# Splitting and gathering rows by TensorE products in a two-block transformer kernel, with the first norm's vectors, the last tiles' turn and the last expert's sums reordered

### What does this kernel compute?

```python
# first block, its opening statement; half a dozen SwiGLUs like it follow
h = h + 0.5 * swiglu(rmsnorm(h, ffn_pre_norm[0]), wg, wu, wd)     # d_ff = 2816
...
# second block, the odd layer's end and the last norm
h = rms_norm(x, norm_ffn) * (1 + sc_f) + sh_f
x = x + g_f * moe_swiglu(h, ...)
out = rms_norm(x, final_norm)

def moe_swiglu(h, router_w, router_b, w_gate, w_up, w_down):      # 8 experts, top 2, d_ff 1408
    logits = h @ router_w + router_b
    top_vals, top_idx = top_k(logits, 2)
    gates = softmax(top_vals)
    combine = sum(one_hot(top_idx) * gates)
    return sum(combine[:, e] * swiglu_2(h, w_gate[e], w_up[e], w_down[e]) for e in range(8))
```

### What was edited?

The first norm's gain has a semaphore of its own and is turned alone; the other vectors are turned in the middle of the first tile, and the first weight block is prepared after four of the eight chunks of the first norm. In each dense FFN the turn of the last tile moves between the two token halves of the down product before it, with buffers of its own for the hidden parts (`HH_END`, `HL_END`). At the router the normed rows are split into high and low parts, gathered by fp32r products with the one-hot matrix, and scaled and shifted after the gather; the rows for the scatter are scaled after the one-hot matrix is made. The two rows of scale and shift are copied out before the square sums. The last place's sums are no longer stored: they are split, brought to their tokens by fp32r products with a turned one-hot matrix, and added; the four gathers come before the last place's end and read zeros where a token's row is of the last place. Cut to its core:

```diff
-        AROW, BROW = XG[:, 0, :], XG[:, 1, :]
-        HOT = SG
+        AROW, BROW = RAWA[:, 0:D], RAWA[:, D:2 * D]
+        ROWS_H = [VH[1][:, 4 * t:4 * t + 4, :].rearrange("p c s -> p (c s)") for t in range(TT)]
+        ROWS_L = [VL[1][:, 4 * t:4 * t + 4, :].rearrange("p c s -> p (c s)") for t in range(TT)]
...
+            pool.wait_ge(ys_zero, 16)
             for t in range(TT):
-                pool.wait_ge(y_written[t], 16 * sum(t < n for n in CHUNKS))
+                pool.wait_ge(y_written[t], 16 * sum(t < n for n in CHUNKS[:-1]))
+            pool.wait_ge(v_turned, ROUNDS[E])
...
+                    to = HH if i < count - 1 else HH_END
+                    nc.scalar.copy(to[:, 0:w], SB[:, 0:w]).then_inc(ht_hi, 1)
...
+                              ).then_inc(in_gain if src == "ffn_pre_norm" else in_vec, 16)
...
-            act.wait_ge(vec_ready, 2)
-            nc.scalar.activation(CS[:, :], vec("c"), ACT.Silu).then_inc(c_ready, 1)
-            high(N_FFN0, vec("ffn_pre"))
-            for c in range(RING):
-                prep(c)
+            act.wait_ge(vec_ready, 1)
+            high(N_FFN0, vec("ffn_pre"), chunks=range(0, 4))
+            prep(0)
+            high(N_FFN0, vec("ffn_pre"), chunks=range(4, DC))
+            prep(1)
+            prep(2)
...
             square_sum(N_FFN0, 1)
+            act.wait_ge(vec_ready, 3)
+            nc.scalar.activation(CS[:, :], vec("c"), ACT.Silu).then_inc(c_ready, 1)
...
+            gathered_row(3, AROW, (GB, UB))
             square_sum(N_OFFN, 0)
+            gathered_row(4, BROW, (MB, SB))
             square_sum(N_OFFN, 1)
             second_rows(N_OFFN)
+            def rows_high_part(t):
+                act.wait_ge((xr_first, xr_second)[t], SCALED[N_OFFN] + 1)
+                nc.scalar.copy(ROWS_H[t], XR[:, t, :]).then_inc(rows_h, 1)
+            rows_high_part(0)
...
-            for k, (row, banks) in enumerate(((AROW, (GB, UB)), (BROW, (MB, SB)))):
-                act.wait_ge(row_mm, 4 + k)
-                nc.scalar.copy(row[:, 0:512], banks[0][:, :])
-                nc.scalar.copy(row[:, 512:], banks[1][:, :]).then_inc(row_done, 1)
-            act.wait_ge(row_mm, 6)
+            rows_high_part(1)
             act.wait_ge(x_ready, 2 * X_FFN4 + 2)
-            nc.scalar.copy(ROWS[1][:, 0:512], GB[:, :])
-            nc.scalar.copy(ROWS[1][:, 512:], UB[:, :]).then_inc(row_done, 1)
+            gathered_row(5, ROWS[1], (GB, UB))
...
-                nc.scalar.copy(VH[0][:, 2 * cp:2 * cp + 2, :], two(ACC[:, 512 * cp:512 * cp + 512])).then_inc(v_hi, 1)
+                for c in (2 * cp, 2 * cp + 1):
+                    ins = nc.scalar.activation(VH[0][:, c, :], ACC[:, c * S:(c + 1) * S], ACT.Identity,
+                                               bias=MOD[:, 72 + c:73 + c], scale=ADA[:, c:c + 1])
+                ins.then_inc(v_hi, 1)
...
+                if j == NE - 3:
+                    for t in range(TT):
+                        act.wait_ge(y_gathered[2 * t], 16)
+                        nc.scalar.activation(XR[:, t, :], XG[:, t, :], ACT.Copy, scale=GATE[:, t, 2:3]).then_inc(y_first, 1)
...
-            place_out(E - 1)
-            for t in range(TT):
-                act.wait_ge(y_gathered[2 * t], 16)
-                nc.scalar.activation(XR[:, t, :], XG[:, t, :], ACT.Copy, scale=GATE[:, t, 2:3]).then_inc(y_first, 1)
+            act.wait_ge(w_used, down_block(b0, NE - 1, NE) + 1)
+            for n in range(2):
+                nc.scalar.copy(YH[:, 512 * n:512 * n + 512], ACC[:, 512 * n:512 * n + 512]).then_inc(last_h, 1)
...
+                hidden_low(count - 1)
                 if not last:
                     prep(b0 + 3 * count)
-                hidden_low(count - 1)
-                if not last:
                     prep(b0 + 3 * count + 1)
...
-            nc.vector.tensor_copy(VT[:, :], MB[:, 0:NV]).then_inc(vec_ready, 1)
-            nc.vector.tensor_copy(ABT[:, :], SB[:, 0:NA]).then_inc(vec_ready, 1)
-            dve.wait_ge(vec_ready, 2)
-            low(U_FFN0, vec("ffn_pre"))
-            for c in range(RING):
-                prep(c)
+            nc.vector.tensor_copy(vec("ffn_pre", 0, 16), MB[:, 0:16]).then_inc(vec_ready, 1)
+            dve.wait_ge(vec_ready, 1)
+            low(U_FFN0, vec("ffn_pre"), range(0, 4))
+            prep(0)
+            low(U_FFN0, vec("ffn_pre"), range(4, DC))
+            prep(1)
+            prep(2)
...
-            dve.wait_ge(row_done, 5)
-            dve.wait_ge(x_turned, 4 * TURNED[N_OFFN] + 4)
             for t in range(TT):
-                if t:
-                    dve.wait_ge(xr_second, SCALED[N_OFFN] + 1)
-                chain.link(nc.vector.tensor_tensor(XR[:, t, :], XR[:, t, :], AROW, ALU.mult))
-                nc.vector.tensor_tensor(XR[:, t, :], XR[:, t, :], BROW, ALU.add).then_inc(rows_ready, 1)
+                dve.wait_ge(rows_h, t + 1)
+                nc.vector.tensor_tensor(ROWS_L[t], XR[:, t, :], ROWS_H[t].bitcast(F32), ALU.subtract).then_inc(rows_l, 1)
...
+            chain.link(nc.vector.tensor_tensor(ENDS[:, 0, :], SLOTF[:, :, 0], SLOTF[:, :, 1], ALU.min))
             at = CONST["window"][0] + P
             count = C[:, at:at + S]
             for t in range(TT):
-                chain.link(nc.vector.tensor_scalar(HOT[:, t, :], count, SLOTF[:, t, 0:1], None, ALU.is_equal))
-                nc.vector.scalar_tensor_tensor(HOT[:, t, :], count, SLOTF[:, t, 1:2], HOT[:, t, :],
-                                               ALU.is_equal, ALU.add).then_inc(hot_ready, 1)
+                nc.vector.tensor_scalar(HOT[:, t, :], count, ENDS[:, 0, t:t + 1], None, ALU.is_equal).then_inc(hot_ready, 1)
...
+            dve.wait_ge(row_done, 5)
+            for t in range(TT):
+                chain.link(nc.vector.tensor_tensor(XR[:, t, :], XR[:, t, :], AROW, ALU.mult))
+                nc.vector.tensor_tensor(XR[:, t, :], XR[:, t, :], BROW, ALU.add).then_inc(rows_ready, 1)
             for cp in range(4):
                 dve.wait_ge(v_hi, cp + 1)
-                nc.vector.tensor_tensor(VL[0][:, 2 * cp:2 * cp + 2, :], two(ACC[:, 512 * cp:512 * cp + 512]),
+                for c in (2 * cp, 2 * cp + 1):
+                    ins = nc.vector.tensor_scalar(T[:, c, :], ACC[:, c * S:(c + 1) * S], ADA[:, c:c + 1],
+                                                  MOD[:, 72 + c:73 + c], ALU.mult, ALU.add)
+                chain.link(ins)
+                nc.vector.tensor_tensor(VL[0][:, 2 * cp:2 * cp + 2, :], T[:, 2 * cp:2 * cp + 2, :],
                                         VH[0][:, 2 * cp:2 * cp + 2, :].bitcast(F32), ALU.subtract).then_inc(v_lo, 1)
-            expert_prep(0, 0)
+                if cp == 1:
+                    expert_prep(0, 0)
...
+                if j == NE - 3:
+                    dve.wait_ge(row_done, 6)
+                    for t in range(TT):
+                        dve.wait_ge(y_first, t + 1)
+                        dve.wait_ge(y_gathered[2 * t + 1], 16)
+                        nc.vector.scalar_tensor_tensor(XR[:, t, :], YB[:, t, :], GATE[:, t, 3:4], XR[:, t, :],
+                                                       ALU.mult, ALU.add).then_inc(y_second, 1)
+                if j == NE - 2:
+                    dve.wait_ge(y_second, 1)
+                    nc.vector.tensor_tensor(XR[:, 0, :], XR[:, 0, :], ROWS[1][:, :], ALU.mult).then_inc(y_weighed, 1)
             tile_low(NE - 1)
-            dve.wait_ge(row_done, 6)
             for t in range(TT):
-                dve.wait_ge(y_first, t + 1)
-                dve.wait_ge(y_gathered[2 * t + 1], 16)
-                chain.link(nc.vector.scalar_tensor_tensor(XR[:, t, :], YB[:, t, :], GATE[:, t, 3:4], XR[:, t, :],
-                                                          ALU.mult, ALU.add))
-                chain.link(nc.vector.tensor_tensor(XR[:, t, :], XR[:, t, :], ROWS[1][:, :], ALU.mult))
+                if t:
+                    dve.wait_ge(y_second, 2)
+                    nc.vector.tensor_tensor(XR[:, t, :], XR[:, t, :], ROWS[1][:, :], ALU.mult).then_inc(y_weighed, 1)
+                dve.wait_ge(y_weighed, t + 1)
+                nc.vector.tensor_tensor(X[:, t, :], X[:, t, :], XR[:, t, :], ALU.add).then_inc(x_most, 1)
+            for n in range(2):
+                at = slice(512 * n, 512 * n + 512)
+                dve.wait_ge(last_h, n + 1)
+                nc.vector.tensor_tensor(YL[:, at], ACC[:, at], YH[:, at].bitcast(F32), ALU.subtract).then_inc(last_l, 1)
+            for t in range(TT):
+                dve.wait_ge(x_most, t + 1)
+                for n in range(2):
+                    at = slice(512 * n, 512 * n + 512)
+                    dve.wait_ge(last_rows, 2 * t + n + 1)
+                    ins = nc.vector.scalar_tensor_tensor(XR[:, t, at], last_bank(t, n), GATE_LAST[:, t:t + 1],
+                                                         ROWS[1][:, at], ALU.mult, ALU.mult)
+                chain.link(ins)
```

(133 more changed lines are left out.)

4 lines of the change are left out of this document (2 added, 2 removed).

### What did one profiled run look like?

One profiled execution on the slowest core, in us unless ns is written; L12 is line 12 of the kernel. 1 busy time (PEld: TensorE's weight loads), 2 busy tenths in 40 slices (PEclk: granted clock), 3 DMA queues, 4 the chain that ended last, 5 costly groups with the idle time before them and its releaser, 6 DMA issues.

```text
span 2167.9 us, 24707 instructions
## 1 busy us (share of the span) xinstructions
PE 1981.4 (91%) x9699; PEld 1647.6 (76%) x9699; DVE 1354.1 (62%) x1826; ACT 992.9 (46%) x1293; POOL 71.0 (3%) x95
## 2 busy tenths in 40 slices
PE   6999799979998999998998899896979999999994
PEld 5787688858887877886786778696768888877773
DVE  4766566656665747666455754548554554588885
ACT  4344433443344644435344433424533444477774
POOL 1000000000000000001000010000000000000000
PEclk9999799999999999999899999998989999999998
DMA  8777377737773346776223585422075756699994
GB/s 284 231 242 246 101 232 234 238 126 238 247 241 100 101 149 202 242 246 189 69 78 117 175 308 190 150 59 89 11 274 162 252 157 217 206 351 360 364 358 151
DMA packets 302346, 432.84 MB, mean 200 GB/s; under 512 B 11987, under 2 KB 253974, under 8 KB 301974
## 3 DMA queue, kind: packets, MB, share of 16 engines
q1 hardware_dynamic: 282208, 356.65, 50.7%
q0 software_dynamic: 17824, 67.02, 9.2%
q10 hardware_dynamic: 2198, 7.59, 0.9%
HBM read 422.31 MB, written 14.68 MB: 202 GB/s over the span
## 4 chain that ended last, share of the span: by engine, by line
PE 73%; issue 11%; DVE 8%; ACT 6%; DMA 2%; ACTq 0%; POOLq 0%; POOL 0%; SPq 0%; DVEq 0%
PE acc L1835 8%; PE acc L1836 8%; PE acc L1837 8%; PE gate_bank L1835 7%; PE gate_bank L1837 7%; PE gate_bank L1836 7%; PE up_bank L1837 6%; PE up_bank L1835 6%; PE up_bank L1836 6%; DVE w_low L1197 3%; ACT w_high L729 2%; PE turn_bank L1947 1%; DMA raw<-in_e_ffn_up 1%; ACT probs L816 1%; ACT normed_rows L735 1%
## 5 line engine op out<-in xcount | busy, mean ns | idle before, releaser
L1197 DVE TENSOR_TENSOR w_low<-raw,w_high 128x2048 fp32r<-128x2048 f32 (+2 forms) x372 | 779.4, 2101 | 478.1 <-ACT w_high L729 477.8
L729 ACT CAST w_high<-raw 128x2048 fp32r<-128x2048 f32 (+2 forms) x372 | 651.2, 1756 | 560.5 <-PE up_bank L1837 257.8
L1835 PE MATMUL acc<-w_high,hidden_high 128*128 128x512 f32 x682 | 275.4, 404 | 16.4 <-DVE hidden_low L1774 9.4
L1836 PE MATMUL acc<-w_low,hidden_high 128*128 128x512 f32 x682 | 269.1, 395 | 0.0
L1837 PE MATMUL acc<-w_high,hidden_low 128*128 128x512 f32 x682 | 268.6, 394 | 0.0
L1835 PE MATMUL gate_bank<-w_high,u_high 128*128 128x512 f32 (+1 forms) x604 | 241.4, 400 | 18.6 <-DVE w_low L1197 7.2
L1837 PE MATMUL gate_bank<-w_high,u_low 128*128 128x512 f32 (+1 forms) x604 | 234.4, 388 | 0.0
L1836 PE MATMUL gate_bank<-w_low,u_high 128*128 128x512 f32 (+1 forms) x604 | 234.2, 388 | 0.0
L1835 PE MATMUL up_bank<-w_high,u_high 128*128 128x512 f32 (+1 forms) x588 | 228.1, 388 | 0.0
L1837 PE MATMUL up_bank<-w_high,u_low 128*128 128x512 f32 (+1 forms) x588 | 227.6, 387 | 0.0
L1836 PE MATMUL up_bank<-w_low,u_high 128*128 128x512 f32 (+1 forms) x588 | 227.2, 386 | 0.0
(11 more groups left out here) (438 smaller groups left out, 2801.3 us busy)
## 6 DMA issues: line engine op xcount, KB each, us to landing
raw<-in_o_exp_gate SPq DMA_DIRECT2D x80, 512.0 KB, 5.4
raw<-in_o_exp_up SPq DMA_DIRECT2D x80, 512.0 KB, 6.9
raw<-in_o_exp_down SPq DMA_DIRECT2D x40, 1024.0 KB, 8.3
raw_ada<-in_e_ada_w POOLq DMA_DIRECT2D x24, 1024.0 KB, 5.8
raw_ada<-in_o_ada_w POOLq DMA_DIRECT2D x24, 1024.0 KB, 5.8
raw<-in_ffn_pre_wg SPq DMA_DIRECT2D x44, 512.0 KB, 5.9
raw<-in_ffn_pre_wu SPq DMA_DIRECT2D x44, 512.0 KB, 6.9
raw<-in_ffn_pre_wd SPq DMA_DIRECT2D x22, 1024.0 KB, 4.9
```

The costliest lines, as they stand in the source:

```text
L729: ins = nc.scalar.copy(dst(WH[c % RING]), src(RAW[RAW_SLOT[c]]))
L1197: ins = nc.vector.tensor_tensor(dst(WL[c % RING]), src(RAW[RAW_SLOT[c]]), dst(WH[c % RING]).bitcast(F32), ALU.subtract)
L1835: nc.tensor.matmul(to, sh, mh, start=first, stop=False, **kw)
L1836: nc.tensor.matmul(to, sh, ml, start=False, stop=False, **kw)
```

### How long did it take before?

| | us |
|---|---|
| time, median of three runs (lowest, highest) | 2170.47 (2170.35, 2173.08) |
| the profiled execution, its own time | 2169.78 |
| its span | 2167.9 |
| TensorE (PE) busy | 1981.4, 91% of the span |
| VectorE (DVE) busy | 1354.1, 62% |
| ScalarE (ACT) busy | 992.9, 46% |
| PE on the chain that ended last | 73% of the span |
| mean granted clock of TensorE | 0.96 of full speed |

### What was predicted before the run?

The span was taken as 91% PE work, which the change does not touch; gains at four places, 5.5 + 7 + 2.5 + 6.5 = 21.5 us, gave 2149 us, with a range of 2142 to 2158.

### What happened to the run time?

Run time stayed within half a per cent, down by 0.34%.

| | before | after |
|---|---|---|
| time, median of 12 runs each (lowest, highest), us | 2171.57 (2169.48, 2173.08) | 2163.22 (2158.87, 2168.16) |
| the profiled execution, its own time | 2169.78 | 2166.56 |
| its span | 2167.9 | 2164.4 |

The ratio is 0.9966 with a 95% interval of [0.9958, 0.9974]: 8.35 us faster by the medians, and 5.6 at the least by the interval. The forecast was 2149 us with a range of 2142 to 2158, so the time lies 5 us above the range, and 8.35 us of the 22.6 forecast against this median of before were had. The two profiled executions differ by less, 3.5 us of span: the one after is 3.3 us slower than its median, the one before 1.8 us faster.

The account below looks back on a forecast made before the run.

Parts of the forecast that it names:

- The start: Start of the kernel: x turned once landed, first cast after four chunks, first block's landing then limits; 5.5 us off.
- The FFN ends: Ends of the five dense FFNs: the 1.4 us wait for the last hidden part goes wholly; 7 us off.
- the step from the wait to the time: Dense FFN ends: the five removed waits were counted in full as time gained, 7 us.
- The router: Router: gather shrinks from 8.88 to about 4 to 7, norm comes 3 to 4 later; 2.5 us off.
- The end: After the last product: 24.6 us become 15.5, 9 off, less 2.5 given back in the last tiles; net 6.5.
- the second term: Last tiles: earlier gathers and row operations, with VectorE busy 65.6 of 80 us, give back about 2.5 us.
- The rival named beforehand: Router row work costs 8 us, last tiles starved by 15, start bound by first block's landing; 2175 us; slower given 0.01.

### Why the prediction missed

The forecast was four gains, 5.5 us at the start, 7 at the ends of the dense FFNs, 2.5 at the router and 6.5 at the end, 21.5 together. 8.35 us came, because two of the four gave nothing that the times show: with the start put back alone the ratio to the kernel before was 0.9967 and with the end put back alone 0.9963, where the whole change has 0.9966. What came is, by these runs, mostly the moved turn and the router: with the turn of the last tiles put back alone the ratio was 0.9987, 4.6 us lost. The router was not tried by itself; its size is from the traces.

**The start (forecast 5.5, had 0.6): wrong step.** It was said that the landing of the first weight block then limits. The first product did come 5.9 us earlier, at 16.00. What limits is the landing of the fourth block: its loads were issued at 15.97 instead of 21.83, its cast started at 30.07 after ScalarE had waited 5.80 us, PE stood 5.72 us, and its clock fell to 1.2 GHz for 6.8 us. Each block slot is reused as it comes free, so an earlier start asks for the next megabyte earlier, and the DMA engines were already full with weights, constants, window bands, modulation weights and two broadcast rows. With 1.9 MB of the small loads moved 20 to 24 us later the cast came at 24.46, and the kernel took 2155.8 us, ratio 0.9917. The gain of the start was there and was lost to the supply.

**The FFN ends (forecast 7, by the times 4.6 with 0.4 to 8.7 allowed): the step from the wait to the time was wrong.** The count of waits was right, five of 1.4 us, and they went wholly. But a wait that ends is worth its length only if what follows is held by the same engine. The next norm begins with the first half's residual update, and that stands on VectorE behind the next weight block's low part (2.29 us), which waits for ScalarE's cast, and that for the end of the down product of the tile before the last. So the norm's first product came only 0.42 us earlier against the last gate product, in each of the five, and PE's next wait grew from 2.44 to 3.69 us at the third FFN. By the next large products it was 3.5 us in all, part of that by the clock. How much the turn is worth in the whole time is open. The clock hides it: between 60 and 2,100 us PE was at 1.2 GHz for 146.8 us before the change and also with the turn put back, and for 157.0 to 163.8 in the six profiles that have the moved turn. That the longer single wait causes this is not shown: with the turn put back the waits are in two pieces again, and 6.8 us of half clock follow them all the same.

**The router (forecast 2.5, had 2.5): as forecast.** Logits later by 1.4 us, a shorter gather, and the row operations hidden under it. The gather itself took 6.1 us at mostly half clock, within the 4 to 7 assumed. From the product ahead of the router to the first expert's tiles the seven profiles with this router are 1.8 to 3.2 us shorter than the kernel before.

**The end (forecast 9 saved and 2.5 given back; had 9.2 and 8.5): the second term was wrong, and it is the largest miss.** From the last down product to the end 15.4 us are left of 24.6; 15.5 were forecast. The last tiles, however (the last 22 of 372 weight blocks), took 73.0 us instead of 64.4. VectorE's slack was judged by its average, 65.6 of 80 us busy, and each of the two additions, gathers and row operations, was counted as small. Without the gathers the stretch took 67.3 us, without the row operations 65.1. Alone the gathers cost 0.7 and the row operations 2.9; together they cost 8.5 here and 5.7 to 8.0 in three other profiles. The row operations stand on VectorE right ahead of the hidden low part that PE waits for, 2.48 us ahead of one and 1.22 ahead of the next; with the gathers ScalarE waits 2.45 us for a weight block just ahead of them. After waits of 1.36 and 2.36 us PE's clock fell to 1.2 GHz for 3.4 us, and once more after the wait of 2.84.

One loss lies outside the four terms: at 1,285 to 1,300 us, where ScalarE waits for a weight block, the kernel after loses 2.7 us of its lead, and the six other kernels of this kind 4.5 to 6.0. Its cause is open.

The rival named beforehand, the start bound by a landing and the last tiles starved, was the right picture of both misses, with 8.5 us in the last tiles where it put 15; the 8 us that it put on the router did not come. It was given too little weight in the range.

### What carries over to other kernels?

Before an earlier start is counted, count the bytes: if the DMA engines are full in that stretch, first move the loads that nobody needs yet. Before a removed wait is counted, follow the next stage's first operation back on its own engine; what moves there is the first estimate of its worth. Work put into a stretch where the engine that prepares weights is 82% busy can cost more than its parts: here 0.7 and 2.9 us alone, and 5.7 to 8.5 together.

### What did the runs show of the hardware?

What TensorE idled does not by itself tell what its clock does next. At the third FFN's end waits of 1.40 and 2.44 us apart left the clock at 2.4 GHz in the kernel before; waits of 1.40 and 2.45 us, with the turn put back, were followed by 6.8 us at 1.2 GHz; and one wait of 3.69 us was followed by 6.8 us at 1.2 GHz and, 24 us later, 3.4 us more. The last recurred in the profile of the kernel with the start put back, which waits in the same way. The twelve times of the kernel after spread over 9.3 us, those of before over 3.6, and sixteen of before on another chip over 8.3; no run tells why.
